# Twenty-one plain matrix products in four waits of TensorE, ahead of search and attention

## What was changed

A helper makes `n` fp32 products of the identity with 384 columns of `uvF`, into a bank of PSUM that no one reads between: bank 6 at the first place, bank 4 at the others. It is called with 3, 3, 6 and 9: ahead of the wait for the last index scores, behind the first search round, behind the round between high and low bits, and ahead of the third block of attention logits, the first that waits for VectorE.

```diff
+            def keep_clock(n, bank=4):
+
+                for _ in range(n):
+                    T.matmul(ps[:, bank, 0:3 * P], ident[:], uvF[:, 0:3 * P], start=True, stop=True)
...
+            keep_clock(3, 6)
             pe.wait_ge(lg_free, len(INDEX))
             side_step(0)
             for r in range(ROUNDS):
                 fold_tile(r)
                 fold_halo(r)
                 side_step(1 + r)
+                if r == 0:
+                    keep_clock(3)
+                if r == 1 + HIGH_BITS:
+                    keep_clock(6)
             for n in range(1 + ROUNDS, len(SIDE)):
                 side_step(n)
...
             def logits(n, q):
                 j, h = divmod(n, H)
                 k = lq.n
+                if k == 2:
+                    keep_clock(9)
                 if k >= 2:
                     pe.wait_ge(ttr_done, k - 1)
```

## What the kernel has to compute

```
h = rmsnorm(x, g_mix)                                        # x: 2048 tokens x 1024
q, c_raw, q_idx, k_idx, w_idx, u_pool = split(h @ w_in)
c = rmsnorm(c_raw, g_kv)                                     # 2048 x 128, shared by 8 heads
q_lat = einsum("bshd,hdc->bshc", q, w_uk)
# per block of 128 queries
rel = relu(einsum("bqid,bsd->bqis", q_idx, k_idx))
score = einsum("bqi,bqis->bqs", w_idx, rel)                  # index scores
score = where(admissible, score, -inf)
vals, idx = top_k(score, 256)                                # search
c_sel = c[idx]
logits = einsum("bqhc,bqkc->bqhk", q_lat, c_sel) * scale - slopes * dist
o_lat = einsum("bqhk,bqkc->bqhc", softmax(logits), c_sel)    # attention
x = x + concat(o_lat @ w_uv, pooled(u_pool)) @ w_o
x = x + conv_glu_ffn(rmsnorm(x, g_ffn))                      # 1024 -> 2 x 2816 -> 1024
y = rmsnorm(x, g_final)
```

## Baseline

| quantity | before |
|---|---|
| time, median of 3 runs | 605.95 us (604.48 to 613.15) |
| the profiled execution, its own time | 607.78 us |
| its span, slowest core (core 3) | 606.0 us |
| spans of the 8 cores | 594.5 to 606.0 us |
| mean granted TensorE clock, core 3 | 0.960 (others 0.964 to 0.979) |
| PE busy | 538.1 us (89%) |
| DVE busy | 407.2 us (67%) |
| ACT busy | 333.4 us (55%) |
| chain that ended last | PE 63%, DVE 24%, ACT 4% |

### Profiler output for the unedited kernel

One profiled execution on the slowest core, in us unless ns is written; L12 is line 12 of the kernel. 1 busy time (PEld: TensorE's weight loads), 2 busy tenths in 40 slices (PEclk: granted clock), 3 DMA queues, 4 the chain that ended last, 5 costly groups with the idle time before them and its releaser, 6 DMA issues.

```text
span 606.0 us, 9804 instructions; the slowest of 8 cores (594.5 to 606.0 us)
## 1 busy us (share of the span) xinstructions
PE 538.1 (89%) x3711; PEld 469.4 (77%) x3711; DVE 407.2 (67%) x947; ACT 333.4 (55%) x624; POOL 75.1 (12%) x47
## 2 busy tenths in 40 slices
PE   3599998968869895899999998969999999999994
PEld 3599985547756673788787897969999999999993
DVE  3479778978989997767536412476666667666665
ACT  2265437868847744366647732446554564545553
POOL 1000000000000005600000000031322332233310
PEclk9989999979999997899999979999999999999998
DMA  8955031001110211000001100732656555655541
GB/s 256 244 199 193 1 108 66 1 0 43 65 35 2 70 36 36 1 1 1 2 0 57 49 1 0 216 107 70 197 186 202 179 175 180 204 178 185 184 150 69
DMA packets 18335, 59.85 MB, mean 99 GB/s; under 512 B 2800, under 2 KB 3696, under 8 KB 18160
## 3 DMA queue, kind: packets, MB, share of 16 engines
q1 hardware_dynamic: 18288, 59.22, 30.3%
HBM read 58.17 MB, written 1.05 MB: 98 GB/s over the span
## 4 chain that ended last, share of the span: by engine, by line
PE 63%; DVE 24%; ACT 4%; issue 3%; SPq 3%; DMA 2%; DVEq 0%; ACTq 0%
PE ps L500 10%; PE ps L502 9%; PE ps L501 9%; PE ps L865 9%; PE ps L779 6%; PE ps L532 6%; DVE junk L1381 5%; PE ps L767 4%; PE ps L590 2%; DMA xraw<-in_x_keys 2%; DVE passed L1394 2%; DVE cnt L1397 2%; DVE junk L1384 2%; SPq L427 2%; DVE prob L1623 1%
## 5 line engine op out<-in xcount | busy, mean ns | idle before, releaser
L500 PE MATMUL ps<-h2H,wL 128*128 128x260 f32 x352 | 100.5, 286 | 3.1 <-DVE h2L L1702 3.0
L502 PE MATMUL ps<-h2H,wH 128*128 128x260 f32 x352 | 100.0, 284 | 0.0
L501 PE MATMUL ps<-h2L,wH 128*128 128x260 f32 x352 | 99.8, 284 | 0.0
L899 ACT ACTIVATE wH<-wraw 128x1024 fp32r<-128x1024 f32 x74 | 76.0, 1050 | 36.7 <-PE ps L502 30.1
L472 POOL TENSOR_TENSOR wL<-wraw,wH 128x1024 fp32r<-128x1024 f32 x22 | 54.5, 2479 | 276.4 <-ACT wH L899 276.4
L1216 DVE TENSOR_TENSOR wL<-wraw,wH 128x1024 fp32r<-128x1024 f32 x52 | 64.6, 1243 | 18.5 <-ACT wH L899 18.5
L500 PEld LDWEIGHTS ps<-h2H,wL 128*128 128x128 f32 x352 | 66.5, 189 | 4.9 <-issue 3.1
L501 PEld LDWEIGHTS ps<-h2L,wH 128*128 128x128 f32 x352 | 66.7, 189 | 0.7
L502 PEld LDWEIGHTS ps<-h2H,wH 128*128 128x128 f32 x352 | 66.8, 190 | 0.0
L532 PE MATMUL ps<-wckR,xraw 128*128 128x192 f32 x256 | 49.9, 354 | 17.3 <-DVE wckR L1237 10.5
L532 PEld LDWEIGHTS ps<-wckR,xraw 128*128 128x128 f32 x256 | 46.1, 208 | 17.5 <-issue 10.9
(11 more groups left out here) (297 smaller groups left out, 1150.3 us busy)
## 6 DMA issues: line engine op xcount, KB each, us to landing
wraw<-in_w_up SPq DMA_DIRECT2D x44, 512.0 KB, 3.5
wraw<-in_w_down SPq DMA_DIRECT2D x22, 512.0 KB, 3.3
xraw<-in_x_keys SPq DMA_DIRECT2D x16, 512.0 KB, 10.4
wraw<-in_w_in SPq DMA_DIRECT2D x12, 512.0 KB, 3.9
wraw<-in_w_o SPq DMA_DIRECT2D x8, 512.0 KB, 3.3
xq<-in_xq SPq DMA_DIRECT2D x1, 1168.0 KB, 13.8
y<-yo SPq DMA_DIRECT2D x4, 256.0 KB, 2.1
wckR<-in_w_ck SPq DMA_DIRECT2D x1, 768.0 KB, 7.7
```

Source lines behind the costliest of these rows:

```text
L500: T.matmul(out, aL, bH, start=start, stop=False)
L501: T.matmul(out, aH, bL, start=False, stop=False)
L502: return T.matmul(out, aH, bH, start=False, stop=stop)
L899: A.activation(part_hi(u), raw(u), ACT.Copy).then_inc(w_hi, 1)
```

## Measured

New time over old: 0.9872, so faster.

The change makes the kernel 1.3% faster: the ratio of after to before is 0.9872, 95% interval 0.9838 to 0.9906. The median of four runs is 603.17 us against 605.22 us for before. In some executions of any of these kernels cores of one die run at a lower clock for a long stretch (here in those of 609.01 and 631.99 us), so ratios and means over the cores go by the others, here 597.34 and 596.05 us, and a trace of such an execution is read on the other die. The prediction was 600.5 us with a range of 596.5 to 605. The ratio times 605.22 us is 597.5 us, near the lower edge.

The account below looks back on a forecast made before the run. The prediction took alternating VectorE and TensorE work, slowed by half clock after waits on the slowest core, as the bound. Gains of 3.7, 0.7 and 1.2 us, less 0.3 overrun, gave 5.3 us: 600.5 us expected, range 596.5 to 605.

Parts of the forecast that it names:

- The fillers fit into the waits: At the four places: fillers last 2.2, 2.2, 4.3 and 6.5 us, the last two overrunning by 0.2 and 0.1 us.
- The start of the search gains 3.7 us: First two places: held clock gains about 3.7 us, 1.5 in the first round and 2.0 in the next two.
- The place between high and low bits gains 0.7 us: Third place, in the search: one fold gained by holding the clock, 0.7 us.
- The start of attention gains 1.2 us: Fourth place, at the attention logits: about 1.2 us gained until VectorE's 4.9 us rank scan takes over.
- Sum 5.3 us, and the slowest core still sets the time: Whole kernel: 5.6 us less 0.3 overrun gives 5.3 us; other cores end 6 us or more earlier.
- This reaches the end: Attention and feed-forward part behind the places: nearly bound by TensorE, so the 5.3 us gain reaches the end.
- The way to end slower: At the waits: clock falls anyway, fillers overrun some 1, 4.5 and 6.6 us, about 618 us; over 2% slower: 0.03.

## Afterwards

### Why the prediction was right, and what it mis-sized

The main cause is the clock of TensorE. Before, TensorE waits for VectorE at four places (2.50, 3.08, 4.07 and 6.39 us on core 3, the slowest of the profiled execution), and the folds and logits around them run at 1.2 GHz. On that core the granted clock over the three stretches that hold the places (115 to 140, 168 to 184 and 222 to 240 us) was 0.80, 0.89 and 0.83; with the waits filled it is 1.00 in all three. The same 21 products with 8 columns instead of 384 bring nothing (ratio 0.9988, interval 0.9964 to 1.0013); with 384 columns the ratio is 0.9872.

- **"The fillers fit into the waits": right in the main, but overruns were forecast at two places where there were none.** The forecast priced a product at 0.72 us, from four real products of 292 columns that took 2.19 us together, and had the third and fourth group overrun their waits by 0.2 and 0.1 us. Groups of 3, 6 and 9 took 2.10, 4.03 and 5.97 us, so a product adds 0.65 us and a group some 0.17 us once; 0.19 and 0.57 us of the waits were left. The time from the first to the third block of logits is 8.06 us with and without nine products in it. That the room is no larger was shown by doubling the products: 0.6% slower than before, 10.3 us above the change on the mean core.
- **"The start of the search gains 3.7 us": right for core 3.** There the way from the first side product to the fourth fold went from 15.0 to 11.2 us, 3.8 us. The terms that the forecast gives for it, 1.5 and 2.0 us, add up to 3.5 and not 3.7. The mean core gained 2.2 us, since the clock had fallen for shorter there.
- **"The place between high and low bits gains 0.7 us": right for core 3 (0.9 us), too little for the others.** The mean core gained 1.5 us, because on the other seven cores half clock lasted longer there. With that place alone the 1.5 us were won and given back later: the mean of the cores moved from 598.8 to 598.6 us.
- **"The start of attention gains 1.2 us": right on the mean.** It gained 1.2 us on the mean core and 1.5 us on core 3. Five cores fell to half clock all the same near 240 us, behind two waits of 1.49 and 0.99 us, the first of them for VectorE's rank scan; the three that did not fall took 14.4 us for this stretch, the others 15.1 to 15.7.
- **"Sum 5.3 us, and the slowest core still sets the time": this is the term that was mis-sized.** The forecast took core 3's lost clock in one execution for that of the timed core. But the slowest core changes: in 22 executions of before seven different cores came last, core 3 once. The ratio of 0.9872 is 7.7 us of 605.22 us, with an interval of 5.7 to 9.8 us, so the forecast gain of 5.3 us lies just outside. On the mean core 5.4 us were won (598.8 to 593.4 us). The remaining 2.4 us are the distance from the mean core to the slowest: 3.9 us on average before, 1.5 us in the two executions of after. With fillers at some of the places, at half length or at double length it was 2.0 to 3.0 us, with eight columns 3.8. So filled waits draw the cores together by some 0.9 to 1.9 us; that it was 2.4 here rests on two executions.
- **That 5.4 us on the mean core match the sum of 5.3 is in part luck.** In the two profiled executions the four places gave 4.9 us on the mean core and 6.2 us on core 3, and the part behind took 1.2 us back on the mean core. The measured median of 603.17 us lies close to the forecast by luck too: it is the mean of 597.34 and 609.01 us, and the ratio gives 597.5 us.
- **"This reaches the end": mostly.** The part behind, from the small product that counts tied scores in attention to the end, took 1.2 us more on the mean core (350.1 to 351.3 us): the clock fell near 342 us on four cores, where before it fell on two, near 350 us, and near 395 us it lasted longer at half on four cores.
- **The way to end slower, a clock that falls all the same so that fillers run at half speed, did not occur.** On all eight cores the four groups took 2.10, 2.10, 4.03 and 5.97 us.

One difference is not the change's: on core 3 the search started 2.3 us earlier than in the profile of before (122.0 against 124.4 us), and TensorE was ahead by as much 30 us into the span, long before the first place; on the mean of the cores the search started 0.2 us earlier. Of that core's 11.4 us, 2.3 are such chance and 2.9 lie in the part behind, where it had lost its clock at 353 us and did not after.

How the places add up is not settled. The first two alone gave 0.9917, the third 0.9967, the fourth 0.9932, together 0.9872: the single gains sum to 1.8%, with intervals of some 0.3% each. By the plain means of the times they sum to 1.3%, as much as the whole, and on the mean core to 3.8 us of 5.4. The traces show that where the clock falls later changes with what was won early: the part behind took 1.2 us more with all four places, 1.3 us more with the first two (four cores read), 2.4 us more with the third alone, and not more with the fourth alone. Why it was so in three cases and not in the last was seen but not tested.

### What to carry to other kernels

Where TensorE waits for another engine and then has short work on the critical path, compare the duration of the same instruction right behind the wait and elsewhere; if it doubles, products that nobody reads can fill the wait, sized from a traced duration so that they end just before it does. Too short gives up part of the gain (half the length gave 0.6% instead of 1.3%), too long costs the overrun (with twice the products the kernel ended 10.3 us later than with the change). On several cores read the clock of each core in more than one execution: the slowest is what is timed, and which core that is changes.

### What the runs showed of the hardware

A busy TensorE can lose its clock too. On core 4 of after, 32 records with 32 columns each ran back to back from 338.4 us; the timeline of PE around them:

```profile
337.51 1.06 PE L791 MATMUL ps<-pt,cK 128*128 128x128 f32 x8
338.40 4.11 PE L736 MATMUL ps<-ptH,cK 128*128 128x32 f32 x32
...
342.75 1.09 PE L779 MATMUL ps<-ident,prob 128*128 128x128 f32 x4
343.64 1.91 PE L791 MATMUL ps<-pt,cK 128*128 128x128 f32 x8
```

and the same core by stretch, the granted clock in the third column from the end:

```profile
340.00:341.00 1.00, 1.00 (x11) 1.00 (x11) 0.00 (x0) 0.00 (x0) 0.00 (x0) 1.00 0.00 0
341.00:342.00 1.00, 1.00 (x9) 1.00 (x8) 0.00 (x0) 0.00 (x0) 0.00 (x0) 0.71 0.00 0
342.00:343.00 1.00, 1.00 (x7) 1.00 (x7) 0.03 (x1) 0.00 (x0) 0.00 (x0) 0.50 0.00 0
```

PE is busy 1.00 of each microsecond, and so are its weight loads (the second pair of figures), yet the clock goes from 1.00 to 0.50 and the value products behind take 1.91 us instead of 1.06. Records of PE overlap and their ends are modelled, so this says that the engine had no idle gap, not how much of it worked. Four of the eight cores showed this in after; on the four others the same 32 records took 3.66 us and the clock stayed full.

A wait does not decide by its length alone: 2.1 us of idle was followed by half clock on six cores at one place and on two at another, and 1.49 and 0.99 us of idle close together were followed by it on five of eight. What stood between and around the waits differed from place to place; which part of that decides was not tested.
